# Masks as rows of K and q, P^T halves side by side, and other orders in an attention stage on 8 cores

### What does this kernel compute?

```python
def rope(x, cos, sin):
    x1, x2 = jnp.split(x, 2, axis=-1)
    return jnp.concatenate([x1 * cos - x2 * sin, x1 * sin + x2 * cos], axis=-1)
...
    q = (rms_norm(c_q, q_norm_g) @ w_uq).reshape(bsz, L, MLA_HEADS, QK_NOPE + QK_ROPE)
    q_nope = q[..., :QK_NOPE]
    q_rope = rope(q[..., QK_NOPE:], cos[:, :, None, :], sin[:, :, None, :])
    c_kv = rms_norm(c_kv, kv_norm_g)
    k_nope = (c_kv @ w_uk).reshape(bsz, L, MLA_HEADS, QK_NOPE)
    v = (c_kv @ w_uv).reshape(bsz, L, MLA_HEADS, V_HEAD)
    k_rope = rope(k_rope, cos, sin)
...
    def attend(qn, qr, q_chunk):
        s = (jnp.einsum('bqhd,bkhd->bhqk', qn, k_nope)
             + jnp.einsum('bqhr,bkr->bhqk', qr, k_rope)).astype(jnp.float32) * scale
        mask = key_chunk[None, :] <= q_chunk[:, None]
        s = jnp.where(mask[None, None], s, NEG_INF)
        p = jax.nn.softmax(s, axis=-1).astype(v.dtype)
        return jnp.einsum('bhqk,bkhd->bqhd', p, v)
```

### Which lines change?

The 32 lower rows of K and q (96 to 127), which held a second copy of rotary parts, now hold marks: mask values of the keys in four rows of K (two for each half of the sequence), and ones in q where a query is in that block and half. The mask matmuls go. The two rotary products of q are added ahead of the score matmul, by GpSimd, so that 32 rows hold them. K's upper 64 rows are the nope part for even and odd heads alike. The late unit's hi and lo parts of P^T lie side by side, and one matmul of 256 columns by the values yields both products, which VectorE adds afterwards. The late unit has two chunks of 512 keys. The three order strings are new. The halo stage's rotary queries are written in attend, and not gathered in the halo stage.

```diff
-         [[(FIRST, 3 * P), (FIRST + 3 * P, 3 * P), (FIRST + 6 * P, 2 * P)]]
-UNITS, PARTS = 3, 3
-PER_HEAD = UNITS * PARTS
+         [[(FIRST, 4 * P), (FIRST + 4 * P, 4 * P)]]
+UNITS, PARTS, LATE_PARTS = 3, 3, 2
+PER_HEAD, GROUPS = 2 * PARTS + LATE_PARTS, PARTS + LATE_PARTS
 P_AT = [0, FIRST, 2 * FIRST]
...
-    "qkkkkkvSSSvvvvvvvvqSSSTSTTSTSTSTVqSSTSVVTSTSVTVkVSTkSSTkSTkSTSkVTqSVTVTSTSVTVSTVvSTSvTSvSvvTVvTvSqvTvSVVTSTSVTVkVSTkSSTk"
...
+    "qkkvvvvvkkvSSSkvvSSSqTTSvTSSTSqTSVTTSVTVTTSSTkSkkSTVSVTSkkTSVVqSSTSTVTTSTVVvvvTSvvSSTvvqSVTTTSVSTSkkSTVSkSvTSVkSTVvSSkST"
...
-        late_hi, late_lo = sb("b_late_hi", [P, 2, 3, P], F32R), sb("b_late_lo", [P, 2, 3, P], F32R)
+        late = sb("b_late", [P, 2, 4, 2, P], F32R)
         q_hi, q_lo = sb("b_q_hi", [P, 2, OC], F32R), sb("b_q_lo", [P, 2, OC], F32R)
-        mask, half_of = sb("b_mask", [P, SEQ // 2], F32R), sb("b_half_of", [P, P], F32R)
 
...
-                return [(own.k_hi[s, e, c0:c0 + w], own.k_lo[s, e, c0:c0 + w], bank[s, 0:w]) for e, s in ((0, slice(0, 64)), (1, slice(64, P)))]
+                return [(own.k_hi[0:NOPE, e, c0:c0 + w], own.k_lo[0:NOPE, e, c0:c0 + w], bank[half(e), 0:w]) for e in range(2)]
             if kind == "q":
-                return [(q_hi[:, i % 2, :], q_lo[:, i % 2, :], qf[:, :])]
+                return [(q_hi[0:NOPE + ROPE, i % 2, :], q_lo[0:NOPE + ROPE, i % 2, :], qf[0:NOPE + ROPE, :])]
...
-                turn = (PARTS * h + x) % 2
-                return late_hi[:, turn, 0:nb], late_lo[:, turn, 0:nb], batch
+                turn = x % 2
+                return late[:, turn, 0:nb, 0], late[:, turn, 0:nb, 1], batch
...
-                    sp.dma_start(p[:, 0:SEQ // 2], ins["mask"]).then_inc(mask_in, 16)
-                    sp.dma_start(p[:, SEQ // 2:SEQ // 2 + P], ins["half_of"]).then_inc(mask_in, 16)
+                    sp.dma_start(k_marks, ins["k_marks"]).then_inc(marks_in, 16)
+                    sp.dma_start(q_marks, ins["q_marks"]).then_inc(marks_in, 16)
...
+            pool.wait_ge(set_, 1)
+            nc.gpsimd.memset(q_lo[MARKED].bitcast(F32), 0.0).then_inc(marked, 1)
+            pool.wait_ge(marked, 1)
+
+            def turn(i):
+                pool.wait_ge(q_scaled, 2 * (i + 1))
+                nc.gpsimd.tensor_tensor(qf[ROPED, :], qf[ROPED, :], qs[ROPED, :], ALU.add).then_inc(q_turned, 1)
+                pool.wait_ge(q_turned, i + 1)
+
...
+                while turned_q < HEADS and UP_AT["q", turned_q, 0] < UP_AT[WEIGHT_FIRST[kind, i]]:
+                    turn(turned_q)
+                    turned_q += 1
...
+                if n == 2:
+                    pool.wait_ge(marks_in, 32)
+                    for e in range(2):
+                        round_hi(nc, own.k_hi[MARKED, e], k_marks, zero[MARKED, 0:1]).then_inc(marked, 1)
+                        pool.wait_ge(marked, 2 + 2 * e)
+                        round_hi(nc, q_hi[MARKED, e], q_marks, zero[MARKED, 0:1]).then_inc(marked, 1)
+                        pool.wait_ge(marked, 3 + 2 * e)
+            for i in range(turned_q, HEADS):
+                turn(i)
...
-                masked = u > 0
-                if masked and n < PER_HEAD:
-                    pe.wait_ge(mask_set, 2)
+                if n == 0:
+                    pe.wait_ge(marked, 5)
                 last = split_matmul(nc, bank[:, 0:w], q_hi[:, e, cols], q_lo[:, e, cols],
-                                    own.k_hi[:, e, k0:k0 + w], own.k_lo[:, e, k0:k0 + w], True, not masked)
-                if masked:
-                    m0 = max(k0 - META if u == 1 else k0 - FIRST, 0)
-                    skip = META if u == 1 and x == 0 else 0
-                    last = nc.tensor.matmul(bank[:, skip:w], half_of[:, :], mask[:, m0:m0 + w - skip], start=False, stop=True)
+                                    own.k_hi[:, e, k0:k0 + w], own.k_lo[:, e, k0:k0 + w], True, True)
                 last.then_inc(scores, 1)
...
-                cols, w = (slice(2 * P, 3 * P), P) if second else (slice(0, 2 * P), 2 * P)
-                his, los = (late_hi[:, (PARTS * h + x) % 2], late_lo[:, (PARTS * h + x) % 2]) if second else (pt_hi[:, x], pt_lo[:, x])
+                        pe.wait_ge(o_read, 2 * h + second)
+                cols = slice(2 * P, 4 * P) if second else slice(0, 2 * P)
+                pairs = late[:, x % 2].rearrange("p c a q -> p c (a q)")
                 blocks = chunk_blocks(u, x)
                 for c, (b, _, _) in enumerate(blocks):
                     values = v[:, b, h % VSLOTS]
-                    end = x == PARTS - 1 and c == len(blocks) - 1
-                    nc.tensor.matmul(ob[:, cols], values, his[:, c], start=(x == 0 and c == 0), stop=False)
-                    last = nc.tensor.matmul(ob[:, cols], values, los[:, c], start=False, stop=end)
+                    end = x == len(CHUNKS[u]) - 1 and c == len(blocks) - 1
+                    if second:
+                        last = nc.tensor.matmul(ob[:, cols], values, pairs[:, c], start=(x == 0 and c == 0), stop=end)
+                    else:
+                        nc.tensor.matmul(ob[:, cols], values, pt_hi[:, x, c], start=(x == 0 and c == 0), stop=False)
+                        last = nc.tensor.matmul(ob[:, cols], values, pt_lo[:, x, c], start=False, stop=end)
                 last.then_inc(pv_done, 1)
 
...
-                nc.vector.tensor_tensor(qf[:, :], pool_bank(("U", n))[:, 0:OC], own.rot[:, i % 2, :], ALU.mult).then_inc(q_turned, 1)
+                bank = pool_bank(("U", n))[:, 0:OC]
+                nc.vector.tensor_tensor(qs[ROPED, :], bank[MARKED], own.rot[MARKED, :], ALU.mult).then_inc(q_scaled, 1)
+                nc.vector.tensor_tensor(qf[0:NOPE + ROPE, :], bank[0:NOPE + ROPE], own.rot[0:NOPE + ROPE, :], ALU.mult).then_inc(q_scaled, 1)
...
-                nc.vector.tensor_tensor(own.o[half(h), h // 2, cols], ob[0:64, cols], o_b[half(h), cols], ALU.add).then_inc(o_done, 1)
+                if not second:
+                    cols = slice(0, 2 * P)
+                    nc.vector.tensor_tensor(own.o[half(h), h // 2, cols], ob[0:64, cols], o_b[half(h), cols], ALU.add).then_inc(o_read, 1)
+                    return
+
+                cols = slice(2 * P, 4 * P)
+                nc.vector.tensor_tensor(o_b[half(h), cols], ob[0:64, cols], o_b[half(h), cols], ALU.add).then_inc(o_read, 1)
+                dve.wait_ge(o_read, n + 1)
+                nc.vector.tensor_tensor(own.o[half(h), h // 2, 2 * P:3 * P], o_b[half(h), 2 * P:3 * P], o_b[half(h), 3 * P:4 * P], ALU.add).then_inc(o_folded, 1)
 
...
+    crossed = np.concatenate([rope[..., ROPE // 2:], rope[..., :ROPE // 2]], -1)
+    uq = np.concatenate([nope, rope, crossed], -1).transpose(2, 0, 1, 3)
...
-        mask = np.zeros((P, SEQ // 2), f32)
-        for half in range(2):
-            mask[half] = np.where(np.arange(SEQ // 2) // CHUNK > 2 * c + half, f32(MASKED), f32(0))
+        k_marks = np.zeros((P - NOPE - ROPE, T), f32)
+        for block in range(2):
+            for half in range(2):
+                k_marks[2 * block + half, META + SEQ // 2 * block:META + SEQ // 2 * (block + 1)] = np.where(np.arange(SEQ // 2) // CHUNK > 2 * c + half, f32(MASKED), f32(0))
```

More of the change, by code:

```diff
@@ L139, in turned_views @@
             latents = lambda cols, w: [(own.lat_hi[:, k, cols], own.lat_lo[:, k, cols], bank[:, k * w:k * w + w], own.gkv[:, k:k + 1]) for k in range(KKV)]
-            ropes = lambda cols, of: [(own.k_hi[s, e, cols], own.k_lo[s, e, cols], bank[s, of], None) for e, s in ((0, slice(64, P)), (1, slice(0, 64)))]
+            ropes = lambda cols, of: [(own.k_hi[ROPED, e, cols], own.k_lo[ROPED, e, cols], bank[0:ROPE, of], None) for e in range(2)]
             if kind == "meta":
@@ L191, in _ @@
             nc.gpsimd.memset(means[:, :], 1.0 / QL).then_inc(set_, 1)
-            nc.gpsimd.memset(own.rot[:, :, :], SCALE).then_inc(set_, 1)
+            nc.gpsimd.memset(own.rot[:, :], SCALE).then_inc(set_, 1)
             nc.gpsimd.memset(own.zero[:, :], 0.0).then_inc(set_, 1)
+            nc.gpsimd.memset(own.qr[:, :], 0.0)
+            nc.gpsimd.memset(own.csum[:, :, :, :], 0.0)
             pool.wait_ge(set_, 5)
@@ L208, in _ @@
             pool.wait_ge(rope_step, 4)
[L209 to L214, removed]
+            nc.gpsimd.tensor_tensor(part(0), part(4), part(5), ALU.subtract).then_inc(roped, 1)
+            nc.gpsimd.tensor_tensor(part(1), part(6), part(7), ALU.add).then_inc(roped, 1)
             for i in range(POOLED_LO, tiles):
@@ L286, in _ @@
             act.wait_ge(set_, 4)
-            nc.scalar.activation(own.rot[64:P, 0, :], ang[64:P, 0:OC], ACT.Copy, scale=SCALE).then_inc(sined, 1)
-            nc.scalar.activation(own.rot[0:64, 1, :], ang[0:64, 0:OC], ACT.Copy, scale=SCALE).then_inc(sined, 1)
+            nc.scalar.activation(own.rot[64:P, :], ang[64:P, 0:OC], ACT.Copy, scale=SCALE).then_inc(sined, 1)
             w = t = scaled = 0
@@ L420, in inverse_root @@
                 then(nc.vector.scalar_tensor_tensor(r, w, 1.5, r, ALU.add, ALU.mult))
```

(88 more changed lines are left out.)

68 lines of the change are left out of this document (32 added, 36 removed).

### Where does the old version spend its time?

The page is one execution under the profiler, slowest core; times in us unless marked ns, Lnnn a source line. Parts: engine busy times, 40 slices in busy tenths (PEclk is TensorE's granted clock), DMA queues, the critical chain, the costliest instruction groups (busy, mean ns, idle before and its releaser), DMA issues. The chain is left out here.

```text
span 660.7 us, 14491 instructions; the slowest of 8 cores (652.7 to 660.7 us)
## 1 busy us (share of the span) xinstructions
PE 607.8 (92%) x4501; PEld 578.5 (88%) x4501; DVE 449.2 (68%) x824; ACT 401.5 (61%) x937; POOL 127.5 (19%) x124
## 2 busy tenths in 40 slices
PE   6899887799999999999999999989889799999992
PEld 5899877698999999999999999975669799999992
DVE  2663447568867878678786878753677957666675
ACT  4466597656866777577775777755454464444433
POOL 0011425504101121101211020602223500000032
PEclk9999899989999999999999999997989999999997
DMA  7565436301000010000000000106667235545501
GB/s 222 191 226 170 142 98 220 98 21 48 3 13 22 29 22 13 1 21 30 21 14 21 1 13 1 65 1 203 161 234 247 96 93 196 190 168 192 183 4 65
DMA packets 22810, 62.16 MB, mean 94 GB/s; under 512 B 2748, under 2 KB 10700, under 8 KB 21836
## 3 DMA queue, kind: packets, MB, share of 16 engines
q1 hardware_dynamic: 22736, 61.23, 29.1%
HBM read 56.86 MB, written 4.37 MB: 93 GB/s over the span
## 5 line engine op out<-in xcount | busy, mean ns | idle before, releaser
L751 ACT ACTIVATE room<-b_ring,neg_max 128x272 f32<-128x272 f32 (+1 forms) x144 | 77.8, 548 | 6.5 <-DVE neg_max L912 6.0
L909 DVE TENSOR_REDUCE b_cmax<-b_ring 128x1 f32<-128x272 f32 (+1 forms) x144 | 72.3, 510 | 9.3 <-PE b_ring L59 5.3
L57 PE MATMUL m_banks<-m_h_hi,m_w_hi 128*128 128x260 f32 x256 | 73.0, 285 | 3.5 <-DVE m_h_lo L1524 3.1
L59 PE MATMUL m_banks<-m_h_hi,m_w_lo 128*128 128x260 f32 x256 | 72.9, 285 | 0.0
L58 PE MATMUL m_banks<-m_h_lo,m_w_hi 128*128 128x260 f32 x256 | 72.9, 285 | 0.0
L860 PE MATMUL b_pool<-identity,room 128*128 128x128 f32 (+1 forms) x416 | 68.7, 273 | 0.2 <-DVE b_pt_lo L932 0.2
L57 PE MATMUL b_ring<-k_hi,b_q_hi 128*128 128x272 f32 (+1 forms) x144 | 53.3, 370 | 4.0 <-ACT room L751 4.0
L932 DVE TENSOR_TENSOR b_pt_lo<-b_pool,b_pt_hi 128x384 fp32r<-128x384 f32 x96 | 52.3, 554 | 5.2 <-ACT b_pt_hi L763 3.0
L70 POOL TENSOR_TENSOR wq_hi<-spare,zero 128x384 fp32r<-128x384 f32 x16 | 13.2, 827 | 214.6 <-PE b_pool L59 214.6
L392 DVE TENSOR_TENSOR p_tile_lo<-room,p_tile_hi 128x1024 fp32r<-128x1024 f32 (+1 forms) x23 | 27.3, 1189 | 38.9 <-ACT p_tile_hi L234 38.5
L57 PEld LDWEIGHTS m_banks<-m_h_hi,m_w_hi 128*128 128x128 f32 x256 | 48.8, 191 | 4.0 <-issue 4.0
(11 more groups left out here) (313 smaller groups left out, 1989.0 us busy)
## 6 DMA issues: line engine op xcount, KB each, us to landing
room<-w_mix SPq DMA_DIRECT2D x30, 512.0 KB, 3.9
m_raw<-w_mix SPq DMA_DIRECT2D x18, 512.0 KB, 4.1
room<-x_keys SPq DMA_DIRECT2D x16, 512.0 KB, 5.0
room<-w_own SPq DMA_DIRECT2D x11, 512.0 KB, 3.3
spare<-w_uq SPq DMA_DIRECT2D x16, 192.0 KB, 2.4
latents<-p_kv SPq DMA_DIRECT2D x1, 2176.0 KB, 9.5
room<-unit_weights SPq DMA_DIRECT2D x2, 768.0 KB, 8.9
spare<-w_kv SPq DMA_DIRECT2D x2, 576.0 KB, 7.2
```

Of the source, the lines that this page charges most:

```text
L57: nc.tensor.matmul(out, w_hi, x_hi, start=start, stop=False)
L59: return nc.tensor.matmul(out, w_lo, x_hi, start=False, stop=stop)
L751: nc.scalar.activation(p[:, at:at + w], ring[:, n % RING, 0:w], ACT.Exp, bias=own.nmax[:, u, h:h + 1], accum_out=own.csum[:, u, h, x:x + 1 ...
L909: nc.vector.tensor_reduce(cmax[:, unit % 2, x:x + 1], ring[:, n % RING, 0:w], AX, ALU.max).then_inc(m_step, 1)
```

### What were the times without the change?

| what | value |
|---|---|
| time, median of 2 runs | 662.93 us (660.9 to 664.97) |
| the profiled execution, its own time | 662.23 us |
| its span on the slowest core (core 6) | 660.7 us |
| spans of all cores | 652.7 to 660.7 us |
| granted TensorE clock, mean of each core | 0.974 to 0.985 of full speed |
| TensorE busy (PE) | 607.8 us, 92% |
| VectorE busy (DVE) | 449.2 us, 68% |
| ScalarE busy (ACT) | 401.5 us, 61% |
| GpSimd busy (POOL) | 127.5 us, 19% |
| mask matmuls (L821) | 64 of 384 columns, 32 of 256 |
| late PV matmuls (L878 and L879, b_late_hi and b_late_lo) | 256 of 128 columns |

### Faster or slower?

Faster: a run takes 4.3% less time than it did.

| | before | after |
|---|---|---|
| time, median | 663.2 us (10 runs) | 633.5 us (11 runs) |
| ratio of after to before, 95% interval | 1 | 0.957 (0.954 to 0.959) |
| spans of cores 4 to 7, mean | 658.1 us | 630.9 us |
| TensorE busy (core 6, as the rows below) | 607.8 us | 582.2 us |
| VectorE busy | 449.2 us | 462.1 us |

The kernel is 4.3% faster: 28.6 us by the ratio, 29.7 us between the two medians. In some executions of every kernel some cores show a granted clock of about 0.93 and take longer, as cores 0 and 1 do in the profiled execution of the changed kernel (0.929 and 0.933), so every row of it here is from core 6, at 0.974, and spans are compared on cores 4 to 7.

What follows compares the result with a forecast made beforehand. The prediction took TensorE's own work to bound attend, where the change acts. From 662.9 us it took 30 us of removed matmuls and added 4, giving 637 us, with a range of 627 to 651.

Steps and rivals of the forecast that it cites:

- TensorE's own work sets the time in attend, 39.30 of 40 us busy: Attend stage: TensorE is the limit, VectorE at 33.00 and ScalarE 30.18; a matmul removed shortens the stage by its start-to-start distance.
- The masks are 15 us: Attend, TensorE: removing 64 mask matmuls of 384 columns (11.5 us) and 32 of 256 (3.7 us) saves 15 us.
- The late PV gives back 14 us, as 128 columns cost what 256 cost: Attend, TensorE: 128 pairs of late PV matmuls become 128 single ones, each saving 0.11 us, 14 us together.
- Two late chunks for three give 1 us: Attend, TensorE: two late chunks in place of three remove 48 short matmuls, about 1 us.
- VectorE gets 9 us net: VectorE: second q product, wider output and fold, against two fewer chunk operations, add 9 us net over 16 heads.
- New waits for VectorE take back 3 to 5 us: Attend: TensorE's new waits for VectorE should cancel 3 to 5 us of the gain.
- GpSimd costs 1 us at the start, and the halo stage gives it back: GpSimd's rotary additions and mask-row rounding before the first score cost 1 us; the halo stage starts about as much earlier.
- The strongest way to the other side is that VectorE's load and the chains through GpSimd stall TensorE, 668 us: Rival: these stalls exceed the 30 us TensorE's work shrinks by, ending near 668 us; no chance of its own given.

### Why was the prediction right in its number, and where it failed?

Main cause. The kernel went from 663.2 to 633.5 us because TensorE, which fills attend, lost 26.7 us of matmuls there, 15.3 of masks and 11.4 of late PV, and because the three order strings were rewritten with it. Neither is enough alone. With the same matmuls taken out of the kernel before and the orders kept, the time fell by 7 us only (0.989 of before, 0.985 to 0.992). With nearly as much matmul work put back into the changed kernel (a fourth product in the place of the mask, the late PV in two) and the new orders kept, it was 0.986 of before (0.982 to 0.991). Together they give 0.957. With the changed kernel's instructions in the old orders it was 1.035.

Point by point:

- "TensorE's own work sets the time in attend, 39.30 of 40 us busy": it held in the changed kernel. 14.5 us of one more product per masked chunk lengthened it by 10 us, the late PV cut in two again, 10.0 us of TensorE, by 7 us, and both together by 19 us. Some two thirds to four fifths of the added matmuls show, not all, since TensorE's waits shrink beside them.
- "The masks are 15 us": 15.3.
- "The late PV gives back 14 us, as 128 columns cost what 256 cost": the rule held, 0.11 us from start to start against 0.12. The size was a little high: 28.2 us became 16.8, so 11.4, since one matmul of 256 columns costs 0.01 us more than one of 128, and the first of a group more again.
- "Two late chunks for three give 1 us": the scores' time fell by 1.5 us.
- "VectorE gets 9 us net": on core 2 it is busy for 13.7 us more in the whole kernel, of which 4.6 lie ahead of 120 us, so 9.1 in attend and behind it. It reached 37.02 of 40 us, 93%, from 340 to 380 us, where 95% was forecast.
- "New waits for VectorE take back 3 to 5 us": this is the step that failed, in size and in its ground. With the new orders TensorE's named waits in attend fell, from 10.8 to 8.9 us, and what they hide in early PV and transposes rose by 2.6, so the net was under 1 us. With the old orders the same instructions took 682.8 us, 22 above the kernel before on that chip, and the named waits were 40.8 us. The prediction priced waits from the busy shares of a stretch, which tell how much room an engine has in sum and nothing of when its result is due. It gave the order strings no term at all. On the changed kernel they are worth 50 us against the old strings. Between kernels that also differ in the late chunks and in GpSimd's addition, the new side is 21 us better with the shortened work on TensorE (0.957 against 0.989 of before, 3.2%) and at most 9 us with nearly the full work (1.4%).
- "GpSimd costs 1 us at the start, and the halo stage gives it back": attend began 1.2 us later and TensorE stood 2.8 us there for GpSimd's lo part of the v weights, where it had stood 3.7 us for VectorE; so about 1 us later, as forecast, though not by a longer wait. The stages behind attend took 214.9 us where they took 214.6, so nothing came back there.
- "The strongest way to the other side is that VectorE's load and the chains through GpSimd stall TensorE, 668 us": that is what happens without the new orders. GpSimd's addition, 0.73 us, kept ScalarE waiting for 16.3 us then. Without the addition the mean span of cores 4 to 7 in the old orders was 658.0 us in place of 677.3.

The forecast of 637 us came close because two omissions met: removed work does not turn into time by itself (7 of 26 us), and the new orders supply what lacks. So the number is in part luck: the prices of the matmuls were sound, and that they would show in full was not argued from anything on the orders.

The Trainium skill, page "TensorE: Matmul & The Clock Gate", section "Back-to-back issue gap", gives about 81 ns a matmul at 128 columns in a stream of weight loads and matmuls, and 262 cycles, 109 ns at 2.4 GHz, at 256 columns as the gap of an isolated one. This trace is near the second (0.12 us) and not the first, as float32r matmuls of 128 columns start 0.11 us apart; by the page's two figures the merge would have saved 128 times 53 ns (twice 81 less 109), 6.8 us as an estimate, where 11.4 were measured. The measurement decides.

The Trainium skill, page "Perfetto Trace Analysis", section "Optimization Strategies", asks to keep the matmul engine as busy as the program's result allows, and where it waits for other engines, to work on those that hold the critical path. The runs agree, with the number: 26.1 us of TensorE's matmuls were worth 7 us where named waits rose to 20.9 us, and 24.5 us of them 19 us where the waits stayed at 6.1 to 8.9 us.

### What carries over to other kernels?

When work is taken from the engine that fills a stage, and the order of the instructions is fixed by hand, the old order may keep most of the gain: measure the removal in both orders, or count on a quarter of it (7 of 26 us here) until the order is made anew. An added step of 0.7 us in a chain cost nothing that shows where its producer ran early, and 1.2 us a head on the mean (19 us over 16 heads) where it did not. A busy share of 80%, as VectorE had in attend, does not tell whether an engine's result comes in time.

### What did the runs show of the hardware?

A TensorE pause of about 2 us, in a stage where it was busy for 3.5 of 4 us or more until then, could be followed by half clock. In the changed kernel with the old order strings, core 7, TensorE's timeline and the stretches around it:

```profile
230.07 0.33 PE L60 MATMUL b_ring<-k_hi,b_q_lo 128*128 128x384 f32 x1
232.30 0.71 PE L894 MATMUL b_o_ps<-b_late,b_v 128*128 128x256 f32 x4 [1.90 <-DVE o L959]
...
233.09 0.67 PE L58 MATMUL b_ring<-k_hi,b_q_hi 128*128 128x512 f32 x1
233.56 0.63 PE L59 MATMUL b_ring<-k_lo,b_q_hi 128*128 128x512 f32 x1
233.99 0.63 PE L60 MATMUL b_ring<-k_hi,b_q_lo 128*128 128x512 f32 x1
```

```profile
228.00:232.00 4.00, 2.40 (x18) 2.05 (x16) 2.39 (x5) 2.40 (x6) 2.56 (x3) 1.00 0.00 0
232.00:236.00 4.00, 3.70 (x18) 3.32 (x19) 3.19 (x7) 1.63 (x5) 0.00 (x0) 0.65 0.38 115
```

After 1.90 us without work the granted clock of the next 4 us was 0.65 in the mean, and a matmul of 512 columns took 0.43 to 0.47 us where it takes 0.23: 1.2 GHz for 2.4. It did not follow each time: such a pause of 1.9 us came in seven heads, and half clock came with two of them on core 7 and with six on core 6 (0.61 to 0.73 in the mean of the 4 us, and 1.00 with the seventh). With GpSimd's addition left out as well, the seven pauses were 1.0 to 1.1 us, and none was followed by half clock on core 6. What decides between them is not shown. The half clock is part of why the scores' time rose from 77.1 to 84.3 us with the old orders.

Besides, a VectorE product of 32 rows by 260 columns took as long as one of 96 rows (433 and 424 ns), so a rotation cut by rows is paid in full for each piece; and a float32r matmul of 128 columns held TensorE nearly as long as one of 256, 0.11 and 0.12 us.
